# An encoder block that loads its input a second time, already transposed, ahead of everything else

## The edit

x is passed in twice: as it was, and as xT, rearranged on the host so that partition p holds the model dimensions k*128+p. Two transfers load xT straight into nT, the first half as the first transfer of all. VectorE multiplies each of the eight slices of nT by its gains in place, and TensorE waits slice by slice. The transposes of x and their bank evictions are gone. The gains are loaded by ScalarE's queue; plain x comes after the third slice of w_in, all constants in one transfer after the fourth, the memory tokens after the fifth. The wait of TensorE for the identity moves behind the projection.

```diff
-            sp.dma_start(ident, consts[:, C_ID:C_ID + P]).then_inc(S["ld_id"], 16)
-            for t in range(TT):
-                sp.dma_start(h[:, t, :], x[t * P:(t + 1) * P, :]).then_inc(S["ld_x"], 16)
-            sp.dma_start(gain[:, :], gains).then_inc(S["ld_cst"], 16)
+            sp.dma_start(nT_flat[:, 0:KC // 2 * SEQ], xT[:, 0:KC // 2 * SEQ]).then_inc(S["ld_xT_lo"], 16)
             sp.dma_start(win[:, 0, :], w_in[0:P, :]).then_inc(ld_win[0], 16)
-            sp.dma_start(cst[:, C_LOGM:C_END], consts[:, C_LOGM:C_END]).then_inc(S["ld_cst"], 16)
-            for k in range(1, KC):
+            sp.dma_start(win[:, 1, :], w_in[P:2 * P, :]).then_inc(ld_win[1], 16)
+            sp.dma_start(nT_flat[:, KC // 2 * SEQ:KC * SEQ], xT[:, KC // 2 * SEQ:KC * SEQ]).then_inc(S["ld_xT_hi"], 16)
+            for k in range(2, KC):
                 sp.dma_start(win[:, k, :], w_in[k * P:(k + 1) * P, :]).then_inc(ld_win[k], 16)
+                if k == 2:
+                    for t in range(TT):
+                        sp.dma_start(h[:, t, :], x[t * P:(t + 1) * P, :]).then_inc(S["ld_x"], 16)
                 if k == 3:
+                    sp.dma_start(cst[:, :], consts).then_inc(S["ld_cst"], 16)
+                if k == 4:
                     sp.dma_start(v_mem, mem.rearrange("(t p) d -> p t d", p=P)).then_inc(S["ld_mem"], 16)
...
         def _(act):
+            act.dma_start(gain[:, :], gains).then_inc(S["ld_gain"], 16)
             act.dma_start(poscol_i[:, :], pos_col).then_inc(S["ld_small"], 16)
...
-            dve.wait_ge(S["ld_cst"], 32)
-            gained(nT, S["xT_mm"], S["xT_ready"], G_MIX, (0, 1, 2, 3))
+            dve.wait_ge(S["ld_gain"], 16)
+            for k in range(KC):
+                if k == 0:
+                    dve.wait_ge(S["ld_xT_lo"], 16)
+                if k == KC // 2:
+                    dve.wait_ge(S["ld_xT_hi"], 16)
+                dve.tensor_scalar(nT[:, k, :], nT[:, k, :], gain[:, G_MIX + k:G_MIX + k + 1], None, ALU.mult).then_inc(S["xT_ready"], 1)
             dve.wait_ge(S["x_sq"], 2)
             mean_square("x", 2, D)
 
+            dve.wait_ge(S["ld_cst"], 16)
             dve.wait_ge(S["ld_small"], 96)
...
-            pe.wait_ge(S["ld_id"], 16)
-            pe.wait_ge(S["ld_x"], 32)
-            transposes(h, None, 0, S["xT_mm"], (0, 1, 2, 3))
-
-            pe.wait_ge(S["xT_ready"], 4)
             for k in range(KC):
+                pe.wait_ge(S["xT_ready"], k + 1)
                 pe.wait_ge(ld_win[k], 16)
                 for t in range(TT):
                     for n in range(4):
...
+            pe.wait_ge(S["ld_cst"], 16)
             pe.wait_ge(S["z_act"], 2)
             pe.wait_ge(S["z_vec"], 2)
             transposes(v_mem, S["memn_ready"], 1, S["mT_mm"], (0, 1, 2, 3))
...
+    def by_column(a):
+
+        return a.T.reshape(KC, P, SEQ).transpose(1, 0, 2).reshape(P, KC * SEQ)
```

More of the change, by code:

```diff
@@ L75, in shape_constants, with encoder_kernel @@
     return c
-def encoder_kernel(nc, x, mem, pos, pos_col, posk, consts, gains, w_in, w_q_b, w_kv_b, rel_cur, rel_prev, w_o,
+def encoder_kernel(nc, x, xT, mem, pos, pos_col, posk, consts, gains, w_in, w_q_b, w_kv_b, rel_cur, rel_prev, w_o,
                    w_mq, w_mkv, w_mo, w_router, b_router, w_gate_up, b_gate_up, w_down, b_down,
@@ L189, in encoder_kernel @@
             ends_ready first_ready tables_ready x_done ms_ready root_ready
-            ld_x ld_id ld_mem ld_cst ld_small ld_lora ld_wo ld_wmq ld_wmo ld_wr ld_late ld_row st_out
+            ld_x ld_xT_lo ld_xT_hi ld_gain ld_mem ld_cst ld_small ld_lora ld_wo ld_wmq ld_wmo ld_wr ld_late ld_row st_out
             vec_chain
-            x_sq xT_mm xT_ready z_mm z_act z_vec mem_sq memn_ready mT_mm mT_ready
+            x_sq xT_ready z_mm z_act z_vec mem_sq memn_ready mT_mm mT_ready
             trig_in sin_ready ones_ready zT_mm zT_ready z_sq zroot_ready qb_mm qb_ready kvb_mm
@@ L1343 @@
     ins = {
-        "x": np.asarray(x)[0], "mem": np.asarray(mem)[0], "pos": pos, "pos_col": pos.reshape(TT, P).T,
+        "x": np.asarray(x)[0], "xT": by_column(np.asarray(x)[0]), "mem": np.asarray(mem)[0], "pos": pos, "pos_col": pos.reshape(TT, P).T,
         "posk": np.repeat(pos.reshape(4, SEQ // 4), NB, axis=0),
```

## What the kernel has to compute

```python
h = x                                             # (1, 256, 1024)
z = rmsnorm(h, g_mix) @ w_in                      # w_in (1024, 1952)
h = h + mixer(z, positions, ...) @ w_o            # dilated attention (8 heads), latent attention (8 heads)
h = h + cross_attention(rmsnorm(h, g_xattn), rmsnorm(mem, g_mem), w_mq, w_mkv, w_mo)   # 256 memory tokens
h = h + moe(rmsnorm(h, g_moe), w_router, w_gate_up, w_down, ...)                       # top 4 of 32 experts
return rmsnorm(h, g_final)

def rmsnorm(x, g):
    return x * rsqrt(mean(x * x, axis=-1) + 1e-6) * g
```

## Where the time went without the edit

| | before |
|---|---|
| device time, median of 3 (lowest to highest) | 1338.37 us (1337.85 to 1338.66) |
| span of the profiled execution, first to last instruction | 1333.9 us |
| busy share of TensorE, VectorE, ScalarE | 91%, 24%, 15% |
| mean granted TensorE clock, as a share of full speed | 0.968 |
| bytes moved, mean rate over the span | 438.70 MB, 329 GB/s |
| bytes of ScalarE's own DMA queue (positions and small tables) | 0.19 MB |
| the 16 transposes of x: start, time | 8.67 us, 3.58 us |
| the 16 transposes of the memory tokens: start, time | 69.01 us, 1.91 us |

### Profiler output for the unedited kernel

The page is one execution under the profiler, slowest core; times in us unless marked ns, Lnnn a source line. Parts: engine busy times, 40 slices in busy tenths (PEclk is TensorE's granted clock), DMA queues, the critical chain, the costliest instruction groups (busy, mean ns, idle before and its releaser), DMA issues.

```text
span 1333.9 us, 17968 instructions
## 1 busy us (share of the span) xinstructions
PE 1211.3 (91%) x6975; PEld 511.5 (38%) x6976; DVE 315.2 (24%) x736; ACT 203.4 (15%) x375; POOL 5.5 (0%) x6
## 2 busy tenths in 40 slices
PE   6999999999699999888888999888999998999985
PEld 3476544585433333322333333223333333333322
DVE  5036543314851211111121111111211121111112
ACT  2020235122211111111111111111111111111111
POOL 0000000000100000000000000000000000000000
PEclk9998859999599999999999999999999999999998
DMA  9600151930099999999999999999799999999995
GB/s 368 248 1 1 50 203 41 328 155 30 0 361 420 418 418 418 418 419 417 417 417 418 418 419 417 419 418 417 291 419 418 416 417 417 419 418 418 418 418 213
DMA packets 81061, 438.70 MB, mean 329 GB/s; under 512 B 8592, under 2 KB 8848, under 8 KB 47152
## 3 DMA queue, kind: packets, MB, share of 16 engines
q1 hardware_dynamic: 80176, 438.22, 80.7%
q10 hardware_dynamic: 864, 0.19, 0.1%
HBM read 437.34 MB, written 1.05 MB: 329 GB/s over the span
## 4 chain that ended last, share of the span: by engine, by line
PE 43%; DMA 23%; SPq 19%; DVE 9%; issue 3%; ACT 1%; DVEq 0%; ACTq 0%
DMA ring<-in_w_gate_up 22%; PE bank L1295 11%; SPq L316 9%; PE bank L1316 9%; SPq L318 8%; PE bank L976 4%; PE bank L1005 2%; PE bank L997 2%; PE bank L1163 2%; PE bank L1154 2%; PE bank L1219 2%; PE bank L1092 2%; PE bank L1113 2%; DVE stage L931 1%; DVE stage L845 1%
## 5 line engine op out<-in xcount | busy, mean ns | idle before, releaser
L1295 PE MATMUL bank<-ring,stage 128*64 128x512 f32 x2112 | 482.8, 598 | 47.7 <-DMA ring<-in_w_gate_up 46.4
L1295 PEld LDWEIGHTS bank<-ring,stage 128*64 128x64 f32 x2112 | 140.1, 137 | 372.1 <-issue 219.0
L1316 PE MATMUL bank<-ring,stage 128*64 128x512 f32 x1056 | 233.9, 595 | 25.2 <-ACT stage L519 25.2
L1316 PEld LDWEIGHTS bank<-ring,stage 128*64 128x64 f32 x1056 | 75.3, 137 | 162.5 <-issue 162.5
L927 DVE TENSOR_SCALAR stage<-bank 128x512 f32<-128x512 f32 x33 | 22.8, 692 | 426.8 <-PE bank L1295 426.8
L516 ACT ACTIVATE stage<-stage 128x512 f32<-128x512 f32 x33 | 20.8, 630 | 521.2 <-DVE stage L927 521.2
L840 DVE CAST stage<-stage 96x64 bf16 x33 | 6.3, 192 | 353.1 <-PE bank L1295 353.1
L1257 PE MATMUL bank<-stage 64*128 64x512 f32 x272 | 67.6, 615 | 0.7 <-ACT stage L525 0.7
L1248 PEld LDWEIGHTS bank<-stage 128*128 128x128 bf16 x1632 | 50.6, 99 | 32.2 <-issue 30.7
L1248 PE MATMUL bank<-stage 128*128 128x64 bf16 x1632 | 54.6, 195 | 5.3 <-DVE stage L825 4.7
L976 PE MATMUL bank<-stage,nT 128*128 128x488 f32 x128 | 54.3, 588 | 2.6 <-DVE nT L571 2.6
(11 more groups left out here) (231 smaller groups left out, 803.4 us busy)
## 6 DMA issues: line engine op xcount, KB each, us to landing
ring<-in_w_gate_up SPq DMA_DIRECT2D x256, 1024.0 KB, 20.3
ring<-in_w_down SPq DMA_DIRECT2D x128, 1024.0 KB, 23.4
ring<-in_w_mkv SPq DMA_DIRECT2D x8, 1024.0 KB, 23.9
stage<-in_w_in SPq DMA_DIRECT2D x8, 976.0 KB, 15.6
ring<-in_w_o SPq DMA_DIRECT2D x1, 4096.0 KB, 13.1
ring<-in_w_mq SPq DMA_DIRECT2D x1, 4096.0 KB, 23.9
stage<-in_w_mo SPq DMA_DIRECT2D x1, 4096.0 KB, 13.2
h<-in_x SPq DMA_DIRECT2D x2, 512.0 KB, 6.2
```

What stands on the lines that cost most here:

```text
L1295: ins = mm(bank[n // 2][lo:lo + BLK, :], xgT[:, k * BLK:(k + 1) * BLK], slot(k)[:, n * 512:(n + 1) * 512], start=False, stop=(k == NGU - 1))
L1316: ins = mm(bank[3][n * BLK:(n + 1) * BLK, :], lhs, slot(NGU + c)[:, j * D + n * 512:j * D + (n + 1) * 512], start=(f == 0), stop=(f == 7))
```

## Timing with the edit

Change in run time: -0.45%.

The changed kernel takes 1330.88 us (median of 20 executions, 1321.56 to 1332.32) against 1337.24 us for the kernel before in the same comparison. The ratio is 0.9955, with a 95% interval of 0.9939 to 0.997: 0.45% or about 6.0 us faster; 0.9955 of the 1338.37 us above is 1332.3 us. Three of the 20 executions before and two of the 20 after are 8 to 10 us shorter than the median, the two at a mean granted clock of 0.978 and 0.979 where the others have 0.967 to 0.971, which is why the interval is wide.

The account below looks back on a forecast made before the run. The prediction took a start-up chain (issues, constants' transfer, gain multiplications, input projection) to bound the kernel where the change acts. Starting the projection 5.1 us earlier, with little or nothing given back by the clock, gave 1333.2 us, range 1330.6 to 1336.0.

Parts of the forecast that it names:

- What the chain loses: Start-up chain before the input projection: the change removes the constants, sixteen transposes and the wait for all gains.
- When the first product starts: Input projection: w_in's first slice lands near 9.65 us, so the projection starts at about 9.7, 5.1 us earlier.
- The clock: Input projection: a low stretch of 2 to 6 us, 1 to 3 us lost; projection stays near 54.3 us.
- The shift carries through to the end: After the projection: TensorE continues almost at once and later weights' transfers hang on it, so the shift reaches the end.
- The way in which it could have ended slower: Input projection: late w_in slices keep the clock low through five of eight, 16 us lost, about 1348 us; chance 0.04.

## Review

### Why the prediction was right in its direction, and where its terms were off

The measured time, about 6 us below the kernel before, lies in the forecast range, and the forecast gain was 5.1 us. The main cause of the outcome is that TensorE's first product of the input projection comes 6.59 us earlier (8.25 us instead of 14.84), and that everything after it follows. It is shown by the changed kernel with one wait made coarser: when TensorE waited for all eight gained slices, the first product came at 13.74 us and the kernel took 1336.61 us against 1336.75 for the kernel before (ratio 1.0002, interval 0.999 to 1.0014), with the transposes still gone. The projection ended 62.98 us into the changed kernel instead of 69.19.

What the chain loses: right. The constants' transfer, the transposes and the four evictions left the chain, as forecast, and one transfer, w_in's first slice, stands in their place. With the wait for the constants alone taken out of the kernel before, the first product came at 13.09 us (and the projection ended at 65.74, as it then took 52.66 us); without transposes but with plain x still loaded first it came at 11.51; the new order brings it to 8.25. So about half of the earlier start, 3.33 us, came without moving plain x back in the queue, and half, 3.26, with it. The first half also holds what it is worth that the 64 KB identity no longer leads the queue, which these runs don't separate.

When the first product starts: mis-sized. The prediction had w_in's first slice land at 9.65 us, 8.45 for 1.74 MB at the rate of the kernel before and 1.2 from then to landing. Measured, 1.74 MB had moved by 7.72 us, and the slice landed at 8.11, 0.4 later: half of the error of 1.5 us is the rate, half the time to landing, and both had been read from the kernel before. Its rate did not carry over to another order of transfers. With the identity (64 KB) loaded ahead of transposed x the changed kernel moved only 0.74 MB by 5.85 us, instead of 1.02, and its first product came at 9.43 us, 1.18 later for 0.16 us' worth of bytes; 0.48 us of the 1.18 is that the slice was issued later. In three traces with the identity first, 1.74 MB had moved by 8.31 to 8.44 us; in three without it, by 7.54 to 7.78. The Trainium skill, page DMA: Bandwidth & Descriptors, section Bandwidth, calls transfers under 64 KB descriptor-dominated and lists 0.95 us for one of 64 KB issued by GpSimd. The 1.18 us here, behind a transfer of just 64 KB issued by SyncE, is of that size, but no run here shows that it has the same cause.

The clock: right. A stretch of 2 to 6 us at the lower clock, costing 1 to 3 us, was foretold, and a projection near 54.3 us. TensorE's weight loads in the changed kernel, from its timeline (start, length, what, idle before), show the stretch:

```profile
9.19 0.34 PEld L982 LDWEIGHTS bank<-stage,nT 128*128 128x128 f32 x1 [0.48 <-issue]
10.01 0.34 PEld L982 LDWEIGHTS bank<-stage,nT 128*128 128x128 f32 x1 [0.47 <-issue]
10.82 0.34 PEld L982 LDWEIGHTS bank<-stage,nT 128*128 128x128 f32 x1 [0.48 <-issue]
11.63 0.34 PEld L982 LDWEIGHTS bank<-stage,nT 128*128 128x128 f32 x1 [0.48 <-issue]
12.45 0.22 PEld L982 LDWEIGHTS bank<-stage,nT 128*128 128x128 f32 x1 [0.48 <-issue]
12.88 0.19 PEld L982 LDWEIGHTS bank<-stage,nT 128*128 128x128 f32 x1 [0.22 <-issue]
13.29 0.19 PEld L982 LDWEIGHTS bank<-stage,nT 128*128 128x128 f32 x1 [0.22 <-issue]
```

Until about 12.4 us a product is issued every 0.81 us, then every 0.41: some 4 us at the lower of the two levels, 1.2 instead of 2.4 GHz, about 2 us lost, against 1.7 before, so the projection takes 54.73 us. The Trainium skill, page TensorE: Matmul & The Clock Gate, section What's actually happening, says that the lower clock is the default and that activity releases it; the trace agrees, 0.81 us apiece for the first five products after 8 idle microseconds.

The shift carries through to the end: right in the main, with a loss that was not foretold. The profiled spans differ by 4.5 us, not 6.21: in these two traces 0.8 us is lost where the clock rises later in the first expert's products, and about 1 in ten expert passes that take 26.87 us instead of 26.75, with VectorE's issue 0.12 us longer at one place. The 0.8 is not shown to come from the change, as one of the three other kernels with transposed x lacks it. So there was luck in the forecast of 5.1: an early start sized 1.45 us too small (9.7 instead of 8.25) met a loss that the sum lacked. How much of the loss is in the measured 6.0 us can't be told, as the executions of either kernel scatter by 3 us and more.

The way in which it could have ended slower, slices of w_in arriving late and holding the clock down, did not happen: TensorE waited once, for the first slice, and never again within the projection. Here the prediction had counted half of the products. It set 3.3 us of products against 2.4 us of transfer for each slice, and 40 products against five slices. The trace has 128 products for eight slices, 16 apiece, and 54.73 / 8 = 6.8 us of products for each, so the margin was twice as wide; and five slices at the lower clock would have lost 80 x 0.41 = 33 us rather than 16. The forecast time rests on neither number.

### What to carry to other kernels

Before the first product, count what the chain waits for, and send ahead only what that product needs: here half of one operand and one slice of the other, with an input passed in already in the layout that TensorE wants, even if it is loaded twice (its rearrangement on the host is outside the device time). To see whether a gain is the earlier start or the work left out, delay the start again with one coarser wait and leave the rest: here that took the time back to 1336.61 us, against 1336.75 before the change and 1330.88 after it. Don't price a start-up transfer by the early rate of another order of transfers: here 1.74 MB had moved by 7.5 to 7.8 us in three traces and by 8.3 to 8.4 in the three whose first transfer was one of 64 KB.

### What was not expected of the hardware

In these traces the record of the granted clock does not show the lower clock at the start. In the changed kernel it stands at 1.00 from the first instruction, though from 8.25 to 12.4 us products are issued at half the later rate (stretch, then busy time and instructions of PE, PEld, DVE, ACT and POOL, then the granted clock, the DMA share and GB/s):

```profile
10.00:12.00 2.00, 2.00 (x4) 1.01 (x3) 0.00 (x0) 0.00 (x0) 0.00 (x0) 1.00 1.02 389
14.00:16.00 2.00, 2.00 (x6) 0.95 (x5) 0.00 (x0) 0.00 (x0) 0.00 (x0) 1.00 1.02 396
```

Three weight loads in the first 2 us stand against five in the second, with the same 1.00 beside them. The 16 transposes of x in the kernel before took 3.58 us, where the 16 of the memory tokens took 1.91 later on; by that they ran near the lower level too, with the record at 1.00.

The transposes had been a warm-up: with a pause of only 0.8 us after them the projection took 52.66 us, the shortest of all, while it took 54.11 to 55.01 in the four programs where TensorE began cold. Against that 52.66 us, the changed kernel's projection is some 2 us longer, which the earlier start more than paid for.

VectorE's loop over the experts, with unchanged code, took 26.87 us a pass instead of 26.75 in all four programs that load transposed x, where instructions ahead of the loop were added and taken away; a fifth program, in which only the gains' transfer and two waits were moved, kept 26.75. The traces show where the 0.12 us lie, in the issue ahead of one multiplication, and not why.
